# The loop for overfull experts moved to the end of TensorE's program, and three constant products left out

### Which function is being tuned?

```python
def hierarchical_moe(h, ...):                      # after each mixer
    ...
    g_prob, g_idx = lax.top_k(group_prob, 1)       # one group of 4
    top_logits, e_idx = lax.top_k(sel_logits, 2)   # two of its 8 experts
    ...
    for e in range(32):
        hid = jax.nn.silu(t @ w_gate[e]) * (t @ w_up[e])        # 1024 -> 256
        out = out + gates[:, e:e + 1] * (hid @ w_down[e])

def s5_mixer(h, ...):                              # mixer of layer 1
    ...
    _, _, x_re, x_im = lax.associative_scan(_complex_affine_combine, (a_re, a_im, bu_re, bu_im), axis=1)
    y = (einsum(x_re, c_re) - einsum(x_im, c_im)) + d_skip * h32
    y = gelu(y)
    a, g = split(y @ w_out, 2, axis=-1)
    return a * sigmoid(g)
```

### What does the change do?

The loop's body is written by a function `windows` at the end of TensorE's program. Behind each branch now stands directly what follows when the loop isn't entered, and the body ends with a branch back there. A branch to the end leads past the two bodies. The branch hint is gone. Apart from that, the wait for `z_used` and the three constant products between `own_chunk(0)` and `earlier_chunks(0)` are gone.

```diff
-WARM = {"start": 2, "choice": (5, 3), "ranks": 1, "regrouping": 2, "recurrence": 3, "last lags": 4}
+WARM = {"start": 2, "choice": (5, 3), "ranks": 1, "regrouping": 2, "last lags": 4}
...
+            branch_at = {}
+
             def layer_moe(layer):
...
                 for before_p, p, after in zip([None] + passes[:-1], passes, passes[1:] + [None]):
-                    if not after:
-                        ahead_of_branch = pe.mark_branch_hint_location()
                     moe_pe(p, before_p, after)
                     if not before_p:
                         pe.wait_ge(count_ready, layer + 1)
                         most = pe.value_load(count_i[0:1, layer:layer + 1], min_val=0, max_val=T)
-                windows, passed_by = f"pe_windows_{layer}", f"pe_passed_by_{layer}"
-                pe.br_cmp(most, CAP, on_true=windows, on_false=passed_by, comp_op="IS_GT").branch_hint(ahead_of_branch)
-                with nc.body(windows, valid_engines=[pe.engine]):
+                branch_at[layer] = nc.cur_bb
+                pe.br_cmp(most, CAP, on_true=f"pe_windows_{layer}", on_false=f"pe_passed_by_{layer}", comp_op="IS_GT")
+                nc.switch_bb(f"pe_passed_by_{layer}")
+                pe.nop()
+
+            def windows(layer):
+
+                with nc.body(f"pe_windows_{layer}", valid_engines=[pe.engine], parent=branch_at[layer]):
                     W = more[layer]
                     pe.wait_ge(main.x_added, 4 * NO * (layer + 1))
...
-                    pe.br(passed_by)
-                nc.switch_bb(passed_by)
-                pe.nop()
+                    pe.br(f"pe_passed_by_{layer}")
...
             own_chunk(0)
-            pe.wait_ge(z_used, 1)
-            keep_warm(0, WARM["recurrence"])
             earlier_chunks(0)
...
             layer_moe(1)
+            pe.br("pe_end")
+            for layer in range(2):
+                windows(layer)
+            nc.switch_bb("pe_end")
+            pe.nop()
```

### Where does the old version spend its time?

The page is one execution under the profiler, slowest core; times in us unless marked ns, Lnnn a source line. Parts: engine busy times, 40 slices in busy tenths (PEclk is TensorE's granted clock), DMA queues, the critical chain, the costliest instruction groups (busy, mean ns, idle before and its releaser), DMA issues.

```text
span 728.0 us, 13207 instructions
## 1 busy us (share of the span) xinstructions
PE 633.8 (87%) x5575; PEld 404.7 (56%) x5575; DVE 192.7 (26%) x499; ACT 136.9 (19%) x301; POOL 190.2 (26%) x226
## 2 busy tenths in 40 slices
PE   8999998999999988999496989999999699596473
PEld 6888886777556646666162655446564366253130
DVE  3234233255231023102012780126302013002003
ACT  3111322232021011020014331004211012010003
POOL 1001120250699997781941000021000000000001
PEclk9999999999998999799799899999999899899898
DMA  9997967555999999999999556965798999999992
GB/s 313 352 296 158 379 172 228 217 198 215 406 421 420 423 419 415 406 425 420 423 381 344 183 160 265 422 273 203 292 423 346 424 421 422 419 421 421 420 396 75
DMA packets 86707, 244.21 MB, mean 335 GB/s; under 512 B 28052, under 2 KB 56948, under 8 KB 62580
## 3 DMA queue, kind: packets, MB, share of 16 engines
q1 hardware_dynamic: 85188, 237.50, 84.7%
q0 software_dynamic: 1056, 5.24, 1.9%
q10 hardware_dynamic: 400, 0.57, 0.3%
HBM read 239.08 MB, written 4.22 MB: 334 GB/s over the span
## 4 chain that ended last, share of the span: by engine, by line
PE 70%; DMA 20%; SPq 3%; issue 2%; DVE 2%; ACT 2%; POOL 0%; DVEq 0%; POOLq 0%
DMA ring<-in_moe_w_down 11%; PE ps L1962 11%; DMA ring<-in_moe_w_up 9%; PE ps L1698 8%; PE ps L2238 8%; PE ps L2002 7%; PE ps L1833 6%; PE ps L2022 4%; PE ps L1701 4%; PE ps L1762 4%; PE ps L1678 3%; PE ps L1829 2%; SPq L467 2%; PE ps L1895 1%; PE ps L1800 1%
## 5 line engine op out<-in xcount | busy, mean ns | idle before, releaser
L1962 PE MATMUL ps<-ring,xg 128*32 128x256 f32 x1904 | 126.3, 405 | 29.2 <-DMA ring<-in_moe_w_gate 15.1
L1962 PEld LDWEIGHTS ps<-ring,xg 128*32 128x32 f32 x1904 | 70.7, 117 | 80.1 <-issue 51.9
L2002 PE MATMUL ps<-ring,hidT 128*32 128x512 f32 x488 | 65.2, 655 | 18.1 <-DMA ring<-in_moe_w_down 14.0
L2022 PE MATMUL ps<-y_sb,pickT 128*128 128x512 f32 x128 | 59.5, 605 | 3.1 <-ACT y_sb L1012 1.6
L1698 PE MATMUL ps<-xnT,ring 128*128 128x256 f32 x256 | 57.8, 382 | 1.1 <-ACT xnT L888 0.8
L845 POOL TENSOR_TENSOR xh<-x,normw 128x1024 f32<-128x1024 f32 x1 | 2.4, 2357 | 213.3 <-DVE x L1413 213.3
L2238 PE MATMUL ps<-ring,yT 128*128 128x512 f32 x128 | 56.3, 595 | 1.6 <-ACT yT L1065 0.9
L1698 PEld LDWEIGHTS ps<-xnT,ring 128*128 128x128 f32 x256 | 47.8, 190 | 9.0 <-issue 1.0
L1418 DVE TENSOR_TENSOR hid<-sg,ps 128x256 f32<-128x256 f32 (+1 forms) x18 | 7.2, 399 | 163.4 <-ACT sg L985 152.2
L2002 PEld LDWEIGHTS ps<-ring,hidT 128*32 128x32 f32 x488 | 16.6, 119 | 51.5 <-issue 44.9
L1833 PE MATMUL ps<-pick,xn 128*128 128x256 f32 x192 | 44.0, 382 | 0.0
(11 more groups left out here) (370 smaller groups left out, 861.2 us busy)
## 6 DMA issues: line engine op xcount, KB each, us to landing
ring<-in_moe_w_up SPq DMA_DIRECT2D x59, 1024.0 KB, 17.3
ring<-in_moe_w_gate SPq DMA_DIRECT2D x59, 1024.0 KB, 12.7
ring<-in_moe_w_down SPq DMA_DIRECT2D x53, 1024.0 KB, 16.8
ring<-in_attn_w_qkv SPq DMA_DIRECT2D x11, 1024.0 KB, 11.8
ring<-in_moe_w_down SPq DMA_DIRECT2D x16, 512.0 KB, 13.2
ring<-in_ssm_w_out SPq DMA_DIRECT2D x8, 1024.0 KB, 12.4
ring<-in_attn_w_o SPq DMA_DIRECT2D x4, 1024.0 KB, 10.5
chunk_inputs<-turned POOLq DMA_DIRECT2D x3, 1024.0 KB, 10.5
```

The costliest lines, as they stand in the source:

```text
L1962: ins = mm(ps[CAP * h:CAP * (h + 1), GUB, F * half:F * (half + 1)], p.xg[:, c, CAP * (ROUND * r + h):CAP * (ROUND * r + h + 1)], w, start= ...
L2002: ins = mm(ps[CAP * h:CAP * (h + 1), DNB + b, :], hidT[:, r, j, CAP * h:CAP * (h + 1)], w, start=(j == 0), stop=(j == FT - 1), tile_positi ...
L2022: ins = mm(ps[:, u, :], p.pickT[rows, r, tt * P:(tt + 1) * P], y_sb[rows, r, 512 * b:512 * (b + 1)], start=(r == 0), stop=(r == p.rounds - 1))
```

### How fast was the old version?

| quantity | value |
|---|---|
| median time of 3 runs | 727.4 us (727.02 to 729.13) |
| profiled execution, its own time | 729.73 us |
| its span | 728.0 us |
| TensorE busy | 633.8 us (87%) |
| VectorE / ScalarE / GpSimd busy | 26% / 19% / 26% |
| mean granted TensorE clock | 0.949 |
| chain that ended last | PE 70%, DMA 20%, SPq 3%, issue 2% |

### Did it help?

About level: a run takes 0.43% less time than it did.

The changed kernel took 725.29 us (median of 22 runs, 722.69 to 727.22) beside 728.84 us of the kernel before (22 runs, 725.63 to 730.66): ratio 0.9957, 95% interval 0.9946 to 0.9969, about 3.1 us faster (the two medians lie 3.55 us apart). The time lies 0.3 us outside the range, in which the kernel before has a share: over 22 runs it took 1.4 us more than the median of 3 from which the forecast was counted. Of the forecast gain itself about half came.

A forecast was written before the change was run, and what follows sets the result against it. TensorE was taken to set the pace where the change acts, with the last expert stage's weight stream following it. 727.4 - 4.5 (branch) - 2.8 (constant products) = 720.1, with a little lost in the stream 720.5 us, range 717.8 to 725.0.

The forecast's parts named there:

- the two expected gains: Layer 0's branch: 4.5 us from the vanished gap; recurrence: 2.77 us from removing the three constant products.
- the gap at layer 0's branch: Between VectorE's addition and the second regrouping: 3.8 us of waiting nearly all recovered, plus up to 0.87 us of slow products.
- The reason given: At layer 0's branch, the unrecorded 3.8 us were read as fetching instructions behind the jump over the loop's body.
- The step that failed is the second: In the recurrence, three constant products from 423.40 to 426.17 us delay work that could start; removal gives 2.77 us.
- near full only from slice 32 of the page on: The profile page was said to show DMA near full only from slice 32 on.
- The third step: In the recurrence without constant products, TensorE is still busy enough for the clock to hold.
- an earlier TensorE moves the whole weight stream: Last expert stage: its loads start when TensorE lets them, so the stream moves too; only a little lost.
- the branch at the end of layer 1 costs nothing: A far jump of some 4 us from 718 us lies beside the final norm and stores, ending at 728.
- The rival in which the branch still stalls without its hint: Layer 0's branch stalls as long: only 2.8 us remain, 724.6 us; with output products at half speed, about 734 (slower: 0.06).

### Why was the prediction wrong?

The kernel got 3.1 us faster and not 6.9, since only one of the two expected gains came, and in the profiles a part of that was lost again to the clock. The main cause is that the three constant products, whose removal was to give 2.8 us, lay over a wait for TensorE's own instructions: without them TensorE stood still for 2.94 us at the same place.

The forecast said that the gap at layer 0's branch would go, with 4.5 us gained: 3.8 us of waiting and up to 0.87 us of slow products. This step was right. The regrouping began 0.05 us after the addition of VectorE that it waits for, and not 3.85, and its 32 products took 1.15 us and not 2.02. With this move alone (the constant products back in place) the recurrence's own products began 4.76 us earlier, 20.68 us after the addition and not 25.44, in two profiles. At the output projection, 31.89 and 32.01 us after the addition beside 36.97, the lead was 5.08 and 4.96 us; the 0.2 to 0.3 us more came from a shorter wait within the recurrence (0.32 and 0.44 us beside 0.78). The time of that kernel was 0.9927 (0.9900 to 0.9955) and 0.9958 (0.9933 to 0.9984) of the kernel before, which is 5.3 and 3.1 us. The reason given, a fetch of instructions behind the jump over the loop's body, fits the runs but was not seen as such: with the hint alone removed the gap was still 3.84 us (one run), so the layout makes it, and it ends in the kernel before 1.5 us after an instruction packet has arrived (it starts at 397.28 us and takes 1.13; TensorE goes on at 399.93). The Trainium skill, Runtime: NRT & Kernel Launch, section Instruction fetch mechanics, says that a taken branch to a block not at hand stalls execution until that block is fetched; the trace agrees, with 3.85 us.

The step that failed is the second: that the constant products "delay work that could start, so their removal gives 2.77 us". The states of the recurrence were ready, and the products did delay the 128 small products that read them; without them these did start 2.8 us earlier. But the 98th of the 128 could not start yet. TensorE stood still for 2.94 us (3.21 and 3.19 in two more profiles), and the gain was at most 0.26 us: from the addition to the projection the changed kernel took 31.63, 31.89 and 33.47 us, beside 31.89 and 32.01 with the constant products put back. What it waited for is a block of instructions. Four things show it: the wait has no releaser among engines and semaphores; an instruction packet starts inside it, at 421.20 us, and TensorE goes on 1.27 us after the packet's end; a wait of 2.60 us put where the constant products had been cost nothing, since the gap shrank to 0.42 us; and with 4 MB of weight loads moved out of the block's way the gap was 0.34 us, the projection began 2.6 us earlier and the kernel took 719.42 us, 0.9866 (0.9837 to 0.9895) of the kernel before. So the constant products were no cost here, and the weight stream lengthened the wait that they covered. In the kernel before with the body in its place, leaving out the same products gave 1.94 us in the trace, with two gaps of 0.40 and 0.76 us, as the blocks end elsewhere there; its time was 0.9989 (0.9960 to 1.0019) of the kernel before, which does not show a gain.

The forecast also read the DMA engines as near full only from slice 32 of the page on. Slices 11 to 22 stand at 9 too, and the 5 of slices 23 and 24 is a mean over a full stream and a pause. In the stretch of the kernel before just ahead of the recurrence's products the share (last number but one) is 1.10:

```profile
417.40:421.40 4.00, 3.44 (x9) 1.18 (x7) 3.90 (x5) 2.86 (x5) 0.00 (x0) 1.00 1.10 348
```

It is such a stream that held up the block of instructions in the changed kernel.

The same section of the Trainium skill says that instructions come in blocks of 16 KiB fetched while the current one runs, mostly hidden because instructions are issued more slowly than blocks are filled. Blocks of about 16 KB the trace confirms (46 packets, 0.75 MB on the page). That they are hidden it does not, where products are as small as here: 128 products and their 128 weight loads pass in 2.0 us, and even with the DMA engines idle the kernel before waited 0.78 us for a block. There the measurement decides.

The third step, that without the constant products TensorE stays busy enough for the clock to hold, was not borne out by the profiles. In all three of the changed kernel the granted clock was at 1.2 GHz for a while in layer 1's router stage, 70 us later, and 2.24, 2.24 and 0.57 us were lost from projection to gather (74.41, 74.41, 72.74 us beside 72.17). In one of them it was low right behind the gap as well, and the projection began 1.6 to 1.8 us later than in the other two. Of the seven profiles of the other kernels one shows the fall in the router stage, with 0.6 us: the kernel before without its hint. From the addition to the end the changed kernel saved 3.2 to 3.6 us (328.3 to 328.7 beside 331.9), and with the products back 5.5 to 5.7; the first agrees with the 3.1 us measured, the second with 5.3 of one set of runs and not with 3.1 of the other. Whether the clock's falls cost the changed kernel time in most of its runs stays open: on one chip it and the kernel with the products back had ratios of 0.9956 and 0.9958, and a mean granted clock of 0.944 each over twelve runs. That the products are missing is not enough for a fall, as the three kernels without them and with short gaps (0.42 us; 0.34 us; 0.40 and 0.76 us) had none in the router stage. This would fit a cause in the long gap; it rests on one profile each.

That an earlier TensorE moves the whole weight stream was right: what was gained up to the gather stayed, as from there to the end it took 222.2 to 222.4 us in the changed kernel and 222.8 before. That the branch at the end of layer 1 costs nothing was right also: from VectorE's last addition there to the end it was 9.1 us before and after. The rival in which the branch still stalls without its hint did not come about.

### What carries over to other kernels?

A body that is seldom entered belongs behind the end of the program, so that the usual path has no taken branch: here it saved 4.8 us in the trace at one branch, and a hint had saved nothing (a gap of 3.85 us with it, 3.84 without). Before a filler is removed from the path, ask what else arrives at its end: data, semaphores, and also the instructions themselves. Many small products in a row use up instructions as fast as they come, and their blocks share the DMA engines with the weight stream, so a load that is not urgent is better issued behind such a stretch. Here that took the changed kernel from a ratio of 0.9957 to 0.9866 (4 runs); in the profiles 2.6 us of it are the block that came earlier, and 2.2 us a fall of the clock that did not come, which may be chance.

### What did the runs show of the hardware?

- Instruction blocks reach TensorE as single packets on a DMA queue of their own, which took 0.9 to 1.4 us each between 380 and 450 us, and where TensorE stands still for one it goes on 1.24 to 1.65 us after the packet's end. It was so at the branch (1.52 us before, 1.49 without the hint, 1.65 with only the products left out) and in the recurrence (1.27, 1.51 and 1.48 us in the three profiles of the changed kernel, 1.24 with a wait put in, 1.50 with the weight loads later).
- The block's arrival does not depend on how long the engine waits meanwhile: counted from layer 0's addition it started at 24.7 us in the changed kernel, 24.8 with the products back and 24.9 with a wait put in; with the weight loads out of its way it started at 21.9, 2.9 us earlier.
- A gap of 3 us in TensorE's work was followed by a fall of the granted clock at once in one profile of three; in the other two the clock was 1.00 until the router stage.
